# Rotating TensorE's transposes over three PSUM banks in the closing stage of a hybrid attention layer

## The chip, the cores and the metric

One Trainium2 chip, all 8 cores. Every core runs the same program on its own 128 of the 1024 tokens; nothing is exchanged between cores. The metric is the device time in microseconds of the slowest core.

## The reference

One decoder layer. The input is normalised and projected once; the columns of the projection feed two branches, and both are gated, normalised and passed through one output projection:

```python
qa, ka, va, za, qb, ckv, zb, iq, ik, iw = split_columns(rmsnorm(h, g) @ w_in)
o_a = dilated_mixture(qa, ka, va)               # branch A: 8 heads, three dilated windows, softmax
y_a = rmsnorm(o_a * silu(za), gain_a)
o_lat = indexed_sparse_attention(qb, kb, ckv, iq, ik, iw)   # branch B: 8 heads, top 256 keys per query,
o_b = einsum('bshc,hcd->bshd', o_lat, w_uv)                 # values are the shared latent ckv (128 wide)
y_b = rmsnorm(o_b * silu(zb), gain_b)
h = h + concat([y_a, y_b]) @ w_out              # 1024 x 1024
return rmsnorm(h, final_norm_gain)
```

## The kernel before, in words

Every engine has its program written out by hand, in one function for each engine, and they meet only at semaphores. Matrix products are made of three matmuls each: every operand is split into a high part (rounded, made by ScalarE) and a low part (the remainder, made by VectorE or GpSimd), and `three` (L827) multiplies high by high, high by low and low by high.

PSUM has 8 banks of 512 columns of float32. TensorE uses it so in the part of the kernel that matters here:

- banks 0 to 3: the scores of a head. Head i uses banks 0 and 1 where i is even, 2 and 3 where it is odd. VectorE's `mask` (L1355) reads them and increments `s_mk`.
- banks 4 and 5: **turns**. A turn (`turn`, L819) is a group of up to four 128x128 transposes on TensorE into one bank. All turns of the kernel stand in one list, `USES` (L104 to L117), 55 in all, and turn number n goes to bank 4 + n % 2 (`tbank`, L318). Each entry names the engine that frees its bank: for every turn near the change that is VectorE, which increments `s_fv`. `freed(n)` counts the increments up to turn n. Before a turn TensorE waits in `bank_free` (L807) until turn n - 2, the last user of the same bank, is freed.
- banks 6 and 7: accumulated values. Banks 2 and 3 hold the output projection's share of branch A once the scores are done; banks 6 and 0 its share of branch B; banks 0 and 1 (`B_UV`) hold the two halves of the product with w_uv.

The closing stage is the sparse branch's probabilities times values. Heads are taken in two groups (gr 0 and 1) of four, and slots (keys) in 8 tiles j. For each (gr, j), in this order:

1. TensorE: `pb_turn` (L1047), turn PB(gr, j): four transposes of probabilities `sm` into the turn's bank.
2. ScalarE: `pb_high` (L749, recorded at L564): `phi` from the bank.
3. VectorE: `pb_low` (L1408, recorded at L1141): `plo` from the bank and `phi`; this frees the bank.
4. TensorE: `pb_values` (L1051): three matmuls of 512 columns (L828 to L830) with the latent, once `s_fv` says that `plo` is there. `phi` and `plo` have four buffers (`NPB`).

TensorE runs two tiles ahead (`LAG_B`): it issues turn (gr, j), then values j - 2, and so on, strictly in this order (L1085 to L1124). The first two turns are followed by the scores of the last head. Behind turn 4 of group 0 it transposes branch A's output (turn `ya`, from `oa`): ScalarE makes `yhi` from it in four pieces (L564), VectorE `ylo` in four pieces (L1419), and that frees the bank. Behind values (0, 7) it begins the output projection of branch A (`part_a`, two steps of three matmuls), then come turn (1, 2), values (1, 0) and `uv_product(0)`. Two further turns, `yb` 0 and `yb` 1, carry branch B's output; turn (1, 7) is the last PB turn.

VectorE's order around it (L1446 to L1485): the eight `pb_low(0, j)`, with the mask of the last head behind j = 1 and `ylo` behind j = 4; then `normalise_b` twice (L1429: a reciprocal, then `zb` times it, L1435, both inputs in SBUF), `y_mean(0)`, then `pb_low(1, j)`.

ScalarE's order (L768 to L785): the eight `pb_high(0, j)`, with the last two heads' `exps` behind j = 1 and 3 and `yhi` behind j = 4; from j = 5 on each is followed by one `w_high` (L545, recorded at L554), the high part of a tile of output weights. GpSimd makes the low part of each such tile (`w_low`, L422, recorded at L427: both inputs in SBUF); after four of them it waits for `y_mean(0)` (L534 to L537). The weights' DMAs are issued by SyncE as buffers come free.

Banks 0 to 3 are read for the last time by `mask` of heads 14 (banks 0, 1) and 15 (banks 2, 3).

Of the kernel before, what the change touches and what calls it, by code (L numbers as in the profile page):

```python
# [47 lines left out]
for _w in SPLITS:  # L48
# [34 lines left out]
HEADS = HA + HB  # L83
# [20 lines left out]
USES = [(("iq",), "V"), (("ik", 0), "V"), (("ik", 1), "V"), (("ckv", 0), "A"), (("ckv", 1), "A"),  # L104
        (("kb", 0), "A"), (("kb", 1), "A"), (("kbT", 0), "V"), (("kbT", 1), "V"), (("qa",), "V")]
# [10 lines left out]
            USES.append((("yb", 0), "V"))  # L116
USES.append((("yb", 1), "V"))  # L117
USE_AT = {name: n for n, (name, _) in enumerate(USES)}


def freed(n):

    return sum(e == "A" for _, e in USES[:n + 1]), sum(e == "V" for _, e in USES[:n + 1])


def rounded(name):

    return sum(e == "V" and m[0] != "P" for m, e in USES[:USE_AT[name] + 1])

# [5 lines left out]
def hybrid_layer(nc, xt, xrows, wfirst, wkeys, wrest, cols, pos, bits, strip_in, caus_in, g_kv_in, g_ik_in,  # L135
# [18 lines left out]
    def sem(name):  # L154
        return ctx.enter_context(nc.semaphore(name))

    with ctx:
# [119 lines left out]
        psum = ctx.enter_context(nc.psum_tensor("psum", [P, 8, 512], F32))  # L277
# [3 lines left out]
        B_UV, B_A, B_B = (0, 1), (2, 3), (6, 0)  # L281
# [24 lines left out]
        s_tr, s_hi, s_fa, s_fv = sem("transposed"), sem("rounded_part"), sem("freed_by_act"), sem("freed_by_dve")  # L306
        s_chi, s_clo, s_pad, s_padv = sem("ckv_rounded"), sem("ckv_split"), sem("q_padded"), sem("v_padded")
        s_keylow = sem("keys_split")
        s_sc, s_mk, s_ex, s_pv = sem("scores"), sem("masked"), sem("exps"), sem("values")
# [6 lines left out]
        block = ctx.enter_context(nc.Block())  # L316

        def tbank(name, lanes=slice(0, P)):  # L318
            return psum[lanes, 4 + USE_AT[name] % 2, :]

        def unit_bank(n):
            return 7 - (n - 1) % 2
# [24 lines left out]
        def _(sp):  # L347
# [40 lines left out]

            sp.wait_ge(s_tr, USE_AT[("kb", 1)] + 1)
            sp.dma_start(strip[:, :], strip_in).then_inc(s_strip, 16)  # L390
            for n in range(4 * STEPS, 7 * STEPS):
                load_w(n)

            sp.wait_ge(s_tr, USE_AT[("K", HA // 2 - 1, 1)] + 1)
            sp.dma_start(h[:, :], xrows).then_inc(s_xr, 16)
# [12 lines left out]
        def _(pool):  # L408
# [91 lines left out]

            pool.wait_ge(s_fa, freed(USE_AT[("kb", 1)])[0])
            shape = [P, T, 2, ROT]
# [7 lines left out]

            pool.wait_ge(s_tr, USE_AT[("kbT", 1)] + 1)
            for q in (qahi, qalo):
# [29 lines left out]
        def _(act):  # L542
# [28 lines left out]
            def natural(dst, name, n):  # L571

                b = tbank(name)
                if n == 0:
                    return [(dst[:, NEAR:SEQ], b)]
                d = dst[:, 0:NEAR].rearrange("p (j two) -> p two j", two=2)
                return [(d[:, 1, :], b[:, 0:256]), (d[:, 0, :], b[:, 256:512])]
# [62 lines left out]
            evac("K", 0)  # L640
            highs(C_ZA, 1, 4)
            part_high(("iq",), (iqst[0:HD, :], tbank(("iq",), slice(0, HD))))
            evac("K", 1)
            highs(C_ZA, 4, 5)
# [25 lines left out]
            for n in range(2):  # L670
                bank_copy(("ckv", n), ckvT[:, n * 512:(n + 1) * 512], tbank(("ckv", n)), scale=kvcol[:, 0:1])
# [132 lines left out]
        def _(pe):  # L804
            te = nc.tensor

            def bank_free(name):  # L807
                n = USE_AT[name]
                if n < 2:

                    pe.wait_ge(s_fea, T // 2 + 1)
                    pe.wait_ge(s_ms, 2)
                    return
                if USES[n - 2][1] == "A":
                    pe.wait_ge(s_fa, freed(n - 2)[0])
                else:
                    pe.wait_ge(s_fv, freed(n - 2)[1])

            def turn(name, tiles):  # L819
                bank_free(name)  # L820
                b = tbank(name)
                for j, v in enumerate(tiles):
                    ins = te.matmul(b[0:v.shape[1], j * P:(j + 1) * P], v, ident[:, :], start=True, stop=True,  # L823
                                    is_transpose=True)
                ins.then_inc(s_tr, 1)
# [126 lines left out]
            for n in range(2):  # L952

                name = ("kb", n)
                bank_free(name)
                pe.wait_ge(s_fa, freed(USE_AT[("ckv", 1)])[0])
                for j in range(4):
                    t = 4 * n + j
                    ins = te.matmul(tbank(name)[:, j * P:(j + 1) * P], ckvT[:, t * P:(t + 1) * P], uk2[:, :],
                                    start=True, stop=True)  # L960
                ins.then_inc(s_tr, 1)
# [112 lines left out]
            def uv_product(gr):  # L1074
                pe.wait_ge(s_ol, gr + 1)
                if gr == 0:
                    pe.wait_ge(s_uv, 16)
                    pe.wait_ge(s_mk, HEADS)
                for n in range(GH):
                    c = (GH * gr + n) * HD  # L1080
                    ins = te.matmul(psum[:, B_UV[gr], n * P:(n + 1) * P], olat[:, n * P:(n + 1) * P],  # L1081
                                    uv[:, c:c + P], start=True, stop=True)
                ins.then_inc(s_uvd, 1)
# [16 lines left out]
            for j in range(T):  # L1100
                pb_turn(1, j)
                pb_values(0, T - LAG_B + j) if j < LAG_B else pb_values(1, j - LAG_B)
                if j == UV_J:
                    uv_product(0)
                for n in PART_A[j]:
                    part_a(n)
                if j == YB_J:
                    pe.wait_ge(s_ob, 1)
                    y_turn(("yb", 0), ob, (0, 1))
# [5 lines left out]
            pe.wait_ge(s_fv, freed(USE_AT[("yb", 0)])[1])  # L1115
            out_part(0, 1, (4,))
            uv_product(1)
            out_part(0, 1, (5,))
            pe.wait_ge(s_ob, 2)
# [442 lines left out]
```

## Time and profile before

| | us |
|---|---|
| median of 2 timed runs | 217.28 |
| lowest, highest | 216.77, 217.79 |
| profiled execution, slowest core | 216.83 |
| its span, first to last instruction (core 5) | 215.0 |
| spans of the 8 cores | 213.2 to 215.0 |
| mean granted TensorE clock of the cores | 0.990 to 0.997 |

The profile comes from one execution; its views are given for core 5, the slowest. A span is counted from the core's first instruction, so the profiled execution's own time is 1.8 us more than the span. Idle time of an engine is written in brackets in the timeline, with what ended it. "x4" in a timeline row is four instructions merged; the time is then of all four.

### The profile page before, as it was taken

How to read it: one execution, taken by the hardware profiler on the slowest of the kernel's cores; microseconds unless marked ns; L12 is line 12 of the kernel's file. 1: busy time of each engine (PE TensorE's matmuls, PEld its weight loads, DVE VectorE, ACT ScalarE, POOL GpSimd, SP SyncE). 2: the span in 40 equal slices, each digit the busy share in tenths (PEclk: the TensorE clock that was granted, in tenths of full speed). 3: DMA queues.
4: the chain of work that ended last, by engine and by line, in shares of the span. 5: the costliest groups of instructions: out<-in, count | busy, mean ns of one | idle time of the engine just before them, and what ended most of it. 6: DMA issues, size and time to landing. Idle time of an engine off the chain costs nothing. (4 is left out here: it accounts for less than half of the span.)

```text
span 215.0 us, 3364 instructions; the slowest of 8 cores (213.2 to 215.0 us)
## 1 busy us (share of the span) xinstructions
PE 196.0 (91%) x1122; PEld 169.5 (79%) x1122; DVE 166.0 (77%) x374; ACT 135.4 (63%) x280; POOL 117.6 (55%) x138
## 2 busy tenths in 40 slices
PE   0599999999899999989999999999999998899980
PEld 0498999999689989858787888889898976688750
DVE  4578999684389999999999996749998785935452
ACT  2679999168685857426456246857677887744232
POOL 2224440539928898999999955335652203862011
PEclk9999999999999999999999999999999999999996
DMA  4999896814830672894722730000741200710002
GB/s 77 270 305 312 226 291 182 216 57 80 209 104 2 122 224 60 186 264 159 199 87 75 205 115 0 5 0 0 213 131 49 93 5 3 136 59 0 5 0 98
DMA packets 13681, 25.91 MB, mean 121 GB/s; under 512 B 2272, under 2 KB 3424, under 8 KB 13664
## 3 DMA queue, kind: packets, MB, share of 16 engines
q1 hardware_dynamic: 13664, 25.70, 43.7%
q8 instruction: 9, 0.15, 0.3%
q14 instruction: 8, 0.07, 0.1%
HBM read 25.17 MB, written 0.52 MB: 119 GB/s over the span
## 5 line engine op out<-in xcount | busy, mean ns | idle before, releaser
L427 POOL TENSOR_TENSOR wlo<-wraw,whi 128x512 fp32r<-128x512 f32 x56 | 73.5, 1343 | 34.2 <-ACT whi L554 32.4
L828 PE MATMUL psum<-whi,uhi 128*128 128x512 f32 (+1 forms) x128 | 50.3, 393 | 0.8 <-POOL wlo L427 0.8
L829 PE MATMUL psum<-wlo,uhi 128*128 128x512 f32 (+1 forms) x128 | 49.0, 383 | 0.0
L830 PE MATMUL psum<-whi,ulo 128*128 128x512 f32 (+1 forms) x128 | 49.0, 383 | 0.0
L554 ACT ACTIVATE whi<-wraw 128x512 fp32r<-128x512 f32 (+1 forms) x62 | 35.9, 619 | 12.7 <-DMA wraw<-wrest 12.6
L1299 DVE TENSOR_SCALAR_CACHE_REDUCE hits<-score,cand 128x1024 uint8<-128x1024 f32 x31 | 39.4, 1270 | 0.0
L828 PEld LDWEIGHTS psum<-whi,uhi 128*128 128x128 f32 x128 | 24.3, 189 | 6.0 <-POOL wlo L427 2.4
L830 PEld LDWEIGHTS psum<-whi,ulo 128*128 128x128 f32 x128 | 24.2, 189 | 4.0
L829 PEld LDWEIGHTS psum<-wlo,uhi 128*128 128x128 f32 x128 | 24.3, 190 | 3.5
L469 POOL TENSOR_TENSOR flo<-fraw,fhi 128x516 fp32r<-128x516 f32 x8 | 10.6, 1320 | 19.9 <-ACT fhi L591 19.9
L1141 DVE TENSOR_TENSOR plo<-psum,phi 128x512 fp32r<-128x512 f32 x16 | 10.9, 690 | 8.7 <-PE psum L830 7.5
L564 ACT ACTIVATE phi<-psum 128x512 fp32r<-128x512 f32 x16 | 9.4, 597 | 8.5 <-PE psum L823 8.4
L828 PE MATMUL psum<-fhi,uhi 128*128 128x256 f32 (+1 forms) x50 | 14.3, 287 | 0.5 <-POOL flo L469 0.4
L830 PE MATMUL psum<-fhi,ulo 128*128 128x256 f32 (+1 forms) x50 | 14.1, 281 | 0.0
L829 PE MATMUL psum<-flo,uhi 128*128 128x256 f32 (+1 forms) x50 | 14.0, 280 | 0.0
L823 PEld LDWEIGHTS psum<-ident,sm 128*128 128x128 f32 x64 | 8.4, 172 | 5.0 <-issue 4.4
L1364 DVE CUSTOM_DVE_ANT_0 sm_a<-psum,strip 128x768 f32<-128x768 f32 x8 | 7.6, 958 | 6.1 <-PE psum L830 5.9
L823 PE MATMUL psum<-ident,sm 128*128 128x128 f32 x64 | 10.0, 281 | 2.3 <-DVE plo L1141 2.0
L1018 PE MATMUL psum<-va,pt 128*128 128x128 f32 x96 | 12.0, 275 | 0.0
L1018 PEld LDWEIGHTS psum<-va,pt 128*128 128x128 f32 x96 | 11.4, 192 | 0.1
L1364 DVE CUSTOM_DVE_ANT_0 sm<-psum,score 128x1024 f32<-128x1024 f32 x8 | 9.6, 1221 | 2.2 <-PE psum L998 2.1
L526 POOL TENSOR_TENSOR klo<-kraw,khi 128x512 fp32r<-128x512 f32 (+1 forms) x8 | 8.0, 1016 | 5.7 <-ACT kraw L569 5.6
(234 smaller groups left out, 459.0 us busy)
## 6 DMA issues: line engine op xcount, KB each, us to landing
wraw<-wrest SPq DMA_DIRECT2D x56, 256.0 KB, 3.7
xraw<-xt SPq DMA_DIRECT2D x7, 512.0 KB, 7.6
fraw<-wfirst SPq DMA_DIRECT2D x8, 258.0 KB, 5.7
wraw<-wkeys SPq DMA_DIRECT2D x6, 224.0 KB, 6.4
xraw<-xt SPq DMA_DIRECT2D x2, 256.0 KB, 5.0
caus<-caus SPq DMA_DIRECT2D x1, 512.0 KB, 5.8
h<-xrows SPq DMA_DIRECT2D x1, 512.0 KB, 5.5
fgain<-fgain SPq DMA_DIRECT2D x1, 512.0 KB, 6.5
```

What stands on the lines that cost most here:

```text
L427: g.tensor_tensor(split_of(c, 1)[:, k, 0:CHUNK_W[c]], raw, hi, ALU.subtract).then_inc(s_wlo, 1)
L469: g.tensor_tensor(flo[:, k, :], fraw[:, k % NX, :], fhi[:, k, :].bitcast(F32), ALU.subtract)\
L554: a.activation(split_of(c, 0)[:, k, 0:CHUNK_W[c]], raw, ACT.Copy).then_inc(s_whi, 1)
L564: ins = a.activation(dst, src, ACT.Copy, **({"scale": scales[n]} if scales else {}))
L823: ins = te.matmul(b[0:v.shape[1], j * P:(j + 1) * P], v, ident[:, :], start=True, stop=True, is_transpose=True)
L828: te.matmul(dst, xh, wh, start=first, stop=False, **kw)
L829: te.matmul(dst, xh, wl, start=False, stop=False, **kw)
L830: return te.matmul(dst, xl, wh, start=False, stop=last, **kw)
L1018: ins = te.matmul(values_a(head), pt[:, head % 2, j * P:(j + 1) * P], va[:, j, head * HD:head * HD + P], start=(j == 0), stop=(j == TA - 1))
L1141: ins = v.tensor_tensor(dst, src, hi.bitcast(F32), ALU.subtract)
L1299: return v.tensor_scalar(hits[:, :], score[:, :], threshold, None, ALU.is_ge, ALU.add, accum_out=cnt[:, 0:1])
L1364: v.tensor_tensor_reduce(out=dst, in0=score_banks(i)[:, 0:n], in1=(strip if i < HA else score)[:, :], scale=-SCALE, scalar=3e38, op0=ALU.a ...
```

## The change

From turn PB(0, 0) on (number 36 of `USES`) the turns rotate over three banks, 4, 5 and 1, and no longer over two. Where a turn stood behind the turn two places earlier, it now stands behind the one three places earlier. The first turn in bank 1, PB(0, 2), has no turn ahead of it there: it waits for the mask of head 14 (`s_mk` at 15), which is the last to read bank 1. The second `uv_product` writes bank 1, so it waits, in addition to what it waited for, for the last turn that used bank 1, `yb` 0. No instruction of work is added, removed or moved. The banks, with the turn whose release each one waits for:

| turn | bank before, waits for | bank after, waits for |
|---|---|---|
| PB(0,2) | 4, PB(0,0) | 1, mask of head 14 |
| PB(0,3) | 5, PB(0,1) | 4, PB(0,0) |
| PB(0,4) | 4, PB(0,2) | 5, PB(0,1) |
| ya | 5, PB(0,3) | 1, PB(0,2) |
| PB(0,5) | 4, PB(0,4) | 4, PB(0,3) |
| PB(0,6) | 5, ya | 5, PB(0,4) |
| PB(0,7) | 4, PB(0,5) | 1, ya |
| PB(1,0) | 5, PB(0,6) | 4, PB(0,5) |
| PB(1,1) | 4, PB(0,7) | 5, PB(0,6) |
| PB(1,2) | 5, PB(1,0) | 1, PB(0,7) |
| PB(1,3) to PB(1,7) | 4 and 5 in turn, PB(1,1) to PB(1,5) | 4, 5, 1, 4, 5, PB(1,0) to PB(1,4) |
| yb 0 | 5, PB(1,6) | 1, PB(1,5) |
| yb 1 | 4, PB(1,7) | 4, PB(1,6) |

```diff
+FIRST_PB = USE_AT[("PB", 0, 0)]
+TURN_BANKS = [4 + n % 2 for n in range(FIRST_PB)]
+TURN_BANKS += [(4 + FIRST_PB % 2, 4 + (FIRST_PB + 1) % 2, 1)[(n - FIRST_PB) % 3] for n in range(FIRST_PB, len(USES))]
+
+def user_before(n):
+    return max((m for m in range(n) if TURN_BANKS[m] == TURN_BANKS[n]), default=None)
...
         def tbank(name, lanes=slice(0, P)):
-            return psum[lanes, 4 + USE_AT[name] % 2, :]
+            return psum[lanes, TURN_BANKS[USE_AT[name]], :]
...
-                if USES[n - 2][1] == "A":
-                    pe.wait_ge(s_fa, freed(n - 2)[0])
+                m = user_before(n)
+                if m is None:
+                    pe.wait_ge(s_mk, HEADS - 1)
+                elif USES[m][1] == "A":
+                    pe.wait_ge(s_fa, freed(m)[0])
                 else:
-                    pe.wait_ge(s_fv, freed(n - 2)[1])
+                    pe.wait_ge(s_fv, freed(m)[1])
...
                 if gr == 0:
                     pe.wait_ge(s_uv, 16)
                     pe.wait_ge(s_mk, HEADS)
+                else:
+                    pe.wait_ge(s_fv, freed(max(m for m in range(len(USES) - 1) if TURN_BANKS[m] == B_UV[1]))[1])
```

## Rows read from the trace of the kernel before

**Rows 1.** The page: busy time of TensorE, and the chain that ended last.

```profile
PE 196.0 (91%) x1122; PEld 169.5 (79%) x1122; DVE 166.0 (77%) x374; ACT 135.4 (63%) x280; POOL 117.6 (55%) x138
...
PE 35%; DVE 4%; issue 3%; ACT 2%; POOL 0%; POOLq 0%; DVEq 0%; ACTq 0%
```

**Rows 2.** Waits from 165 us on: who waited for whom, total us, times, longest.

```profile
PE psum L823 <- DVE plo L1141: 2.0, 3, 1.1
...
PE psum L823 <- DVE ylo L1419: 0.3, 1, 0.3
```

**Rows 3.** Timeline of TensorE: start us, us, instruction [idle before it <- releaser].

```profile
173.77 0.63 PE L823 MATMUL psum<-ident,sm 128*128 128x128 f32 x4 [0.21 <-DVE plo L1141]
...
178.72 0.71 PE L823 MATMUL psum<-ident,sm 128*128 128x128 f32 x4 [0.77 <-DVE plo L1141]
...
182.09 0.47 PE L828 MATMUL psum<-phi,chi 128*128 128x512 f32 x1
...
182.87 0.60 PE L823 MATMUL psum<-ident,sm 128*128 128x128 f32 x4
...
186.07 0.39 PE L829 MATMUL psum<-wlo,yhi 128*128 128x512 f32 x1
186.30 0.40 PE L830 MATMUL psum<-whi,ylo 128*128 128x512 f32 x1
187.77 0.63 PE L823 MATMUL psum<-ident,sm 128*128 128x128 f32 x4 [1.07 <-DVE plo L1141]
188.15 0.48 PE L828 MATMUL psum<-phi,chi 128*128 128x512 f32 x1
```

**Rows 4.** Timeline of VectorE in the same stretch.

```profile
172.93 1.29 DVE L1141 TENSOR_TENSOR plo<-psum,phi 128x512 fp32r<-128x512 f32 x2
...
175.27 0.69 DVE L1141 TENSOR_TENSOR plo<-psum,phi 128x512 fp32r<-128x512 f32 x1
...
179.17 1.12 DVE L1419 SCALAR_TENSOR_TENSOR ylo<-psum,gains,yhi 128x128 fp32r<-128x128 f32 x4 [0.59 <-ACT yhi L564]
...
183.13 0.69 DVE L1141 TENSOR_TENSOR plo<-psum,phi 128x512 fp32r<-128x512 f32 x1 [0.48 <-PE psum L830]
...
186.93 1.29 DVE L1141 TENSOR_TENSOR plo<-psum,phi 128x512 fp32r<-128x512 f32 x2
```

**Rows 5.** Timeline of ScalarE in the same stretch.

```profile
177.99 1.14 ACT L564 ACTIVATE yhi<-psum,gains 128x128 fp32r<-128x128 f32 x4 [0.21 <-PE psum L823]
...
181.25 0.60 ACT L564 ACTIVATE phi<-psum 128x512 fp32r<-128x512 f32 x1 [0.60 <-PE psum L823]
181.75 0.62 ACT L554 ACTIVATE whi<-wraw 128x512 fp32r<-128x512 f32 x1
182.43 0.60 ACT L564 ACTIVATE phi<-psum 128x512 fp32r<-128x512 f32 x1
```

**Rows 6.** Timelines: VectorE beside GpSimd in the closing stage, and VectorE without it.

```profile
172.51 0.42 DVE L1383 TENSOR_TENSOR oa<-oa,za 128x256 f32<-128x256 f32 x1
...
183.94 1.34 DVE L1435 TENSOR_TENSOR zb<-zb,rden 128x256 f32<-128x256 f32 x1
...
185.52 1.29 DVE L1435 TENSOR_TENSOR zb<-zb,rden 128x256 f32<-128x256 f32 x1
...
182.45 2.54 POOL L427 TENSOR_TENSOR wlo<-wraw,whi 128x512 fp32r<-128x512 f32 x2 [0.43 <-ACT whi L554]
```

**Rows 7.** Timelines of VectorE and GpSimd about 85 us.

```profile
85.19 1.76 DVE L1305 TENSOR_TENSOR clo<-proji,chi 128x1024 fp32r<-128x1024 f32 x1
...
84.58 1.30 POOL L427 TENSOR_TENSOR wlo<-wraw,whi 128x512 fp32r<-128x512 f32 x1
...
85.83 2.28 POOL L427 TENSOR_TENSOR wlo<-wraw,whi 128x512 fp32r<-128x512 f32 x1
```

**Rows 8.** Windows: busy us (instructions) of PE, PEld, DVE, ACT, POOL; clock, DMA share, GB/s.

```profile
177.00:181.00 4.00, 2.93 (x19) 2.14 (x18) 2.45 (x6) 3.04 (x9) 0.27 (x1) 1.00 0.00 0
...
208.90:215.00 6.10, 0.00 (x0) 0.00 (x0) 2.26 (x6) 1.73 (x5) 0.55 (x1) 0.68 0.22 86
```

## The prediction, on record before the changed kernel ran

> **What bounds the kernel now.** I read the page first. TensorE is busy for 196.0 us of 215.0, and the chain that ended last names it far ahead of every other engine [rows 1]. So a change is worth what it takes out of TensorE's idle time, as long as nothing else becomes late in its place. Next I read the waits of the closing stage. TensorE stands before a turn (L823) three times for `plo`, 2.0 us together, and once for `ylo`, 0.3 us [rows 2]. The timeline gives the places: turn (0,2) at 173.77, turn (0,5) at 178.72 with 0.77 idle, turn (0,6), which is the one that waits for `ylo`, and turn (1,2) at 187.77 with 1.07 idle [rows 3]. The other seven cores show the same four stalls, so what core 5 gains all gain. From turn (1,2) to the end of TensorE's work its stream has no further wait of note.
>
> The idle time in brackets is too small for a sum. Matmuls of 512 columns follow each other at 0.23 us, though each is recorded at 0.40 (186.07 and 186.30, [rows 3]); so the place where turn (1,2) could have started is 186.53, and it lost 1.24 us. Counted so (0.17 more than the bracket has) the four places lose about 0.37, 0.95, 0.47 and 1.24 us, 3.0 in all.
>
> **The change part by part.** No instruction is added or removed; only waits change. The stages in which the bank was the limit now run until the next thing is late. I follow the order on the trace's clock. TensorE's prices: a turn takes 0.38 us (187.77 to 188.15), a values step 0.78 (182.09 to 182.87) [rows 3]. From the end of a `plo` to the turn that it releases pass 0.15 us (172.93 and 0.69 give 173.62, the turn starts at 173.77) [rows 3, 4].
>
> *Turn (0,2) to `ya`.* The mask of head 14 was done before the row at 172.51 on the same engine [rows 6], so the new wait of turn (0,2) costs nothing and it starts at 173.40. Then come three pairs of turn and values; values (0,2) need the `plo` of 175.27, which is free at 175.27 + 0.69 + 0.15 = 176.11 [rows 4], just where TensorE arrives (173.40 + 2 x 1.16 + 0.38 = 176.10). VectorE is busy with the last mask ahead of that `plo`, and none of this moves. Turn `ya` starts at 176.11 + 0.78 = 176.89. It takes 0.60, and ScalarE begins `yhi` 0.08 later, at 177.57, where it was 177.99 [rows 5].
>
> *Turns (0,5), (0,6).* Turn (0,5) now waits for the `plo` of tile 3, the next on VectorE behind 175.27, done by about 176.65: no wait, start 177.27 in place of 178.72. Turn (0,6) waits for `plo` 4 and no longer for `ylo`; it starts at 178.4.
>
> *Turn (0,7): a new stall.* TensorE arrives at 177.27 + 2 x 1.16 = 179.6, but this turn now stands behind `ya`. `yhi` takes 1.14, `ylo` follows 0.04 later and takes 1.12 [rows 4, 5]: 177.57 + 1.14 + 0.04 + 1.12 = 179.87, and with 0.15 the turn starts at 180.02. So 0.45 of the stall comes back here. A stalled turn of these tiles takes 0.71 to its end (178.72, [rows 3]), then 0.10, `phi` 0.60 and 0.10 (182.43 to 183.13, [rows 4, 5]): `plo` 7 starts at 181.53, where it was 183.13.
>
> *Turns (1,0) to (1,2).* Values (0,5) wait 0.16 for their `plo` behind `ylo` and start at about 180.65. From there TensorE is free to run: 0.78 for these, then turn, values, turn, values (2.32), `part_a` (6 x 0.233 = 1.40) and turn (1,2) (0.38): it would reach values (1,0) at 185.53; before it was 188.15. The bank would allow this. What is late next is `plo` of (1,0), because VectorE does `normalise_b` twice ahead of it.
>
> *`normalise_b`, where the size is decided.* The two multiplications of 128x256 take 1.34 and 1.29 us, while `oa` times `za`, the same size, took 0.42 [rows 6]. GpSimd's pair of weight tiles ends at 182.45 + 2.54 = 184.99, and the first multiplication ends 0.29 us behind it, at 185.28. About 85 us the same is seen from both sides: `clo`, issued at 85.19, lasts until 1.07 us after GpSimd's tile has ended at 85.88, and the next tile, issued at 85.83, takes 2.28 in place of 1.30 [rows 7]. So two such instructions don't run together: the later one waits for the earlier, and at a handover the one that has waited goes first.
>
> Hence the phase against GpSimd counts. ScalarE can issue `phi` 5 1.04 after 177.57, at 178.61; a `w_high` follows 0.50 behind, takes 0.62, and GpSimd starts 0.08 after it (181.25, 181.75, 182.45; [rows 5, 6]): 178.61 + 0.50 + 0.62 + 0.08 = 179.81. Its tiles follow at 1.25: 181.06 and 182.31, the last one until 183.60. The first multiplication comes 0.81 after `plo` 7 starts (183.13 to 183.94), at 182.34. That is 0.03 us behind the tile of 182.31. I take it as it comes out: it waits until 183.60 and ends at 183.89. The fourth tile was ready and runs behind it until 183.56 + 1.29 + 0.29 = 185.14; the second multiplication ends 0.29 later, 185.43. `plo` (1,0) starts 0.12 later (186.81 to 186.93), at 185.55, and values (1,0) at 185.55 + 0.69 + 0.15 = 186.39. Gain: 188.15 - 186.39 = 1.76 us.
>
> The page "SBUF — State Buffer" of the Trainium skill, in its section "Who interferes with whom", states this as a rule: a VectorE instruction with two SBUF inputs and a GpSimd instruction that reads SBUF hold one port pair by an exclusive lock, first come, first served. The 1.34 us against 0.42 agree. Without the rule one would price both multiplications at 0.42, and the sum would be the 2.6 us of the first rival.
>
> *Behind that* TensorE's stream had no wait for a bank, so nothing more is gained, and what is gained is kept only if the next waits have room. Turns (1,3) on wait for older tiles than before: nothing. `uv_product(0)` needs ScalarE's latent copy, which follows values (0,7), itself 1.6 us earlier. `uv_product(1)`'s new wait for `yb` 0 costs nothing: the `out_part` in front of it waits for the same release already, and without that cover it would cost what `ylo` takes for two pieces at most, some 0.6 us by half of the row of four [rows 4]. The tail (norms, last DMAs) follows TensorE's end unchanged. Bounds of the whole: at most 2.6 us, by TensorE's own arrival; at least 0.38, worked out below as the second rival.
>
> Sum on the profiled execution: 216.83 - 1.76 = 215.07, say 215.1. That execution lies 0.45 below the median shown, 217.28, of two runs 1.0 apart; I keep 215.1 and let the range reach up.
>
> **The rivals.**
>
> *The multiplication gets in first.* If it is issued 0.1 us earlier relative to GpSimd, it runs at the handover at 182.35 and ends at 182.64, the second waits only for the tile that ends at 183.90 and ends at 184.19, `plo` (1,0) is done at 185.0, and TensorE reaches values (1,0) at its own 185.53. Gain 2.62, time 214.2. For it: the margin is 0.03 us, less than the 0.05 by which my latencies scatter. Against it: the sum as it stands.
>
> *The stall only moves from the turn to the values.* If VectorE comes to `normalise_b` no earlier than before, `plo` (1,0) still ends at 187.62, and values (1,0) start at 187.77: the gain is 0.38 and the time 216.45. For it: VectorE was the releaser of every stall. Against it: VectorE is idle 0.59 and 0.48 us before its instructions in this stretch, waiting for ScalarE and TensorE [rows 4], so it follows them.
>
> *Slower: the clock falls.* TensorE's granted clock is 1.00 in the stretch with its worst stalls, and 0.68 in the last 6.1 us, in which TensorE does nothing [rows 8]. If the new pattern of stalls (0.45, 0.16 and up to 0.9 in front of values (1,0)) let it fall to the 1.2 GHz level, every microsecond of its stream would cost one more, by the ratio of the two levels (no row here shows it at work on the lower); it decides once more than about 1.8 us of TensorE's work runs at that level, and 4 us of it would give 216.83 - 1.76 + 4 = 219.1. Against it: the stalls become shorter and fewer, and the longer ones of before left the clock at 1.00.
>
> *The change doesn't do what it says* (a wait left out or a bank still shared): the table of banks shows every turn behind an older release except turn (0,7), so I give this nothing of its own.
>
> **How the numbers follow.** The forecast (gain 1.5 to 2.0) 0.45; the multiplication first (2.3 to 2.8) 0.33; only moved (0.2 to 0.6) 0.10; something between these 0.08; slower 0.04. The range goes from 213.9 (the first rival less some run-to-run scatter) to 216.8 (the second rival and 0.35 of scatter). All but the clock's case lie within 2% of before, which is 4.3 us and about what a measurement of this kernel can tell from no change: faster by over 2% 0.02, within 0.95, slower by over 2% 0.03.
>
> **What would show it.** In the changed profile: turns (0,2), (0,5), (0,6) and (1,2) with no idle time for `plo` or `ylo` before them; a stall of about 0.3 to 0.45 at turn (0,7), ended by `ylo`; the first multiplication of `normalise_b` 1.6 us long or so, ending 0.29 behind a GpSimd tile; values (1,0) idle until `plo`; and from there the same spacing to the end, everything 1.8 us earlier. If the first multiplication takes 0.3 to 0.5 and values (1,0) start without idle time, the first rival holds. If values (1,0) start less than 0.8 us earlier, my picture of VectorE's queue is wrong, and if any stretch before 208 shows a clock under 1.00, the last one.

## The result, and the profile after

| | before | changed |
|---|---|---|
| median us (runs) | 216.77 (10) | 214.45 (11) |
| profiled execution, slowest core | 216.83 | 214.86 |
| its span | 215.0 (core 5) | 213.1 (core 1) |
| spans of the 8 cores | 213.2 to 215.0 | 211.2 to 213.1 |

The ratio of changed to before is 0.9905, 95% interval 0.9877 to 0.9932: 2.1 us less (0.0095 x 216.8; the interval is 1.5 to 2.7 us, and the two medians lie 2.3 apart). So the gain is clear of the noise, and smaller than the 2% that the prediction set for "faster". The forecast was 215.1 with 1.76 us gained.

The page, as in [rows 1]:

```profile
PE 195.4 (92%) x1122; PEld 170.1 (80%) x1122; DVE 165.9 (78%) x374; ACT 135.5 (64%) x280; POOL 117.4 (55%) x138
...
PE 38%; DVE 3%; issue 3%; ACT 1%; POOL 0%; POOLq 0%; DVEq 0%
```

The same work in a shorter span, with more of the chain on TensorE. The waits from 165 us on, for TensorE, in the changed kernel. Its lines stand lower by 9 to 15: 836 is the old 823, 841 to 843 the old 828 to 830, 1156 the old 1141, 1434 the old 1419, 1450 the old 1435, and on ScalarE and GpSimd 573, 563 and 436 are the old 564, 554 and 427. The kernels of the experiments differ from one of the two by a line or two.

```profile
PE psum L841 <- DVE plo L1156: 0.7, 1, 0.7
```

This is all that is left of [rows 2]. No turn waits for `plo` or `ylo` in the list; one values step does. The timeline of TensorE shows the places, first three rows of before (the start of the stage, turn `ya`, the start of the last matmul):

```profile
171.60 1.04 PE L823 MATMUL psum<-ident,sm 128*128 128x128 f32 x8
...
177.36 0.60 PE L823 MATMUL psum<-ident,oa 128*128 128x128 f32 x4
...
208.46 0.39 PE L830 MATMUL psum<-whi,ylo 128*128 128x512 f32 x1
```

and the changed kernel:

```profile
171.72 1.04 PE L836 MATMUL psum<-ident,sm 128*128 128x128 f32 x8
...
173.53 0.60 PE L836 MATMUL psum<-ident,sm 128*128 128x128 f32 x4
...
176.96 0.60 PE L836 MATMUL psum<-ident,oa 128*128 128x128 f32 x4
177.39 0.64 PE L836 MATMUL psum<-ident,sm 128*128 128x128 f32 x4
...
179.51 0.40 PE L843 MATMUL psum<-phi,clo 128*128 128x512 f32 x1
180.05 0.72 PE L836 MATMUL psum<-ident,sm 128*128 128x128 f32 x4
180.56 0.50 PE L841 MATMUL psum<-phi,chi 128*128 128x512 f32 x1
...
185.02 0.60 PE L836 MATMUL psum<-ident,sm 128*128 128x128 f32 x4
186.28 0.47 PE L841 MATMUL psum<-phi,chi 128*128 128x512 f32 x1 [0.67 <-DVE plo L1156]
...
206.51 0.39 PE L843 MATMUL psum<-whi,ylo 128*128 128x512 f32 x1
```

Read it against [rows 3]. The stage begins at 171.72 here and at 171.60 in the trace of before, so 0.12 is to be taken off every time here before it is compared. Turn (0,2) follows without idle time at 173.53, turn (0,5) at 177.39 where it was 178.72, turn (1,2) at 185.02 where it was 187.77. Turn (0,7) at 180.05 starts 0.54 after the last matmul ahead of it and not 0.23: the new stall behind `ya`, 0.31 us, too short to get a bracket. And the 1.07 us in front of turn (1,2) have become 0.67 in front of values (1,0).

VectorE and GpSimd in the same stretch, timelines of each:

```profile
178.78 1.13 DVE L1434 SCALAR_TENSOR_TENSOR ylo<-psum,gains,yhi 128x128 fp32r<-128x128 f32 x4 [0.47 <-ACT yhi L573]
179.82 1.28 DVE L1156 TENSOR_TENSOR plo<-psum,phi 128x512 fp32r<-128x512 f32 x2
181.57 0.69 DVE L1156 TENSOR_TENSOR plo<-psum,phi 128x512 fp32r<-128x512 f32 x1 [0.47 <-PE psum L843]
182.18 0.17 DVE L1448 RECIPROCAL rden<-denom 128x4 f32<-128x4 f32 x1
182.38 1.52 DVE L1450 TENSOR_TENSOR zb<-zb,rden 128x256 f32<-128x256 f32 x1
183.93 0.18 DVE L1448 RECIPROCAL rden<-denom 128x4 f32<-128x4 f32 x1
184.14 1.19 DVE L1450 TENSOR_TENSOR zb<-zb,rden 128x256 f32<-128x256 f32 x1
...
185.44 1.89 DVE L1156 TENSOR_TENSOR plo<-psum,phi 128x512 fp32r<-128x512 f32 x3
...
179.83 5.22 POOL L436 TENSOR_TENSOR wlo<-wraw,whi 128x512 fp32r<-128x512 f32 x4 [9.59 <-ACT whi L563]
```

GpSimd's four tiles now run on end. With 1.25 between starts and 1.29 for one, the third starts at 182.33 and ends at 183.62. The first multiplication was issued at 182.38, 0.05 behind that start, and ended at 183.90, 0.28 behind the tile's end. The other seven cores show the same: the first multiplication is issued 0.04 to 0.05 behind the start of the third tile. VectorE therefore reaches `plo` (1,0) at 185.44, where it was 186.93 [rows 4].

A measure that leaves out what the cores do before this stage: **the stage's length**, from the start of the first two turns (171.72 above) to the end of the last matmul record (206.51 + 0.39). For the 8 cores of each profiled run it is:

| kernel | stage, us, the 8 cores | time against before, 95% interval |
|---|---|---|
| before | 37.20 to 37.26 | |
| changed | 35.16 to 35.20 | 0.9905 (0.9877 to 0.9932) |
| e1, one turn alone | 36.80 to 36.89 | 0.9984 (0.9951 to 1.0016) |
| e2, before, GpSimd later | 35.92 to 35.98 on 4 cores, 36.17 to 36.80 on 4 | 0.9979 (0.9954 to 1.0003) |
| e3, changed, GpSimd later | 34.28 to 34.30 on 4 cores, 34.71 to 35.37 on 4 | 0.9892 (0.9847 to 0.9937) |
| e4, changed, `ya` in bank 0 | 34.26 to 34.31 | 0.9857 (0.9817 to 0.9898) |
| e5, three banks up to turn (1,1) | 35.61 to 35.65 | 0.991 (223.67 of 225.73) |
| e7, weights one tile earlier | 34.68 to 34.72 | 0.988 (223.04 of 225.73) |
| e8, as e4 | 34.28 to 34.31 | 0.985 (222.40 of 225.73) |
| e9, changed again | 35.18 to 35.23 | 0.990 (223.54 of 225.73) |

The change shortens the stage by 2.0 to 2.1 us on every core (2.04 in the median), which agrees with the 2.1 of the times. Some executions show a lower mean granted clock and take longer, and those of the last four kernels and of before beside them did (0.90 to 0.97, some 4% longer), so their medians are set against before's 225.73 of that time, without an interval, whereas the intervals above leave such executions out. In their traces the granted clock is 1.00 from 180 us to TensorE's last matmul on every core, and the changed kernel's stage (e9) is 35.2 us again, so their stage lengths can be set beside the others.

### The profile page after: what moved, and what is told of

It is laid out like the page before. It is cut to its first block and busy times, and to the rows that moved or that the text cites. A ratio compares the mean times of both kernels' runs of the same rounds, so it can differ in the third digit from the quotient of the medians.

```text
span 213.1 us, 3365 instructions; the slowest of 8 cores (211.2 to 213.1 us)
## 1 busy us (share of the span) xinstructions
PE 195.4 (92%) x1122; PEld 170.1 (80%) x1122; DVE 165.9 (78%) x374; ACT 135.5 (64%) x280; POOL 117.4 (55%) x138
## 5 line engine op out<-in xcount | busy, mean ns | idle before, releaser
L723 ACT ACTIVATE sm<-sm,shift 128x1024 f32<-128x1024 f32 x8 | 9.2, 1151 | 2.7 <-DVE shift L1379 2.7
```

## The experiments

The theory: TensorE waited for a bank, and behind that wait VectorE was late as well. With three banks TensorE gains only as far as VectorE comes forward too, and VectorE is held up by `normalise_b`, whose two multiplications each end just behind a GpSimd tile. The rivals: the bank itself was the limit; the multiplications are long of themselves.

**e1. One turn alone.**

```diff
-TURN_BANKS = [4 + n % 2 for n in range(FIRST_PB)]
-TURN_BANKS += [(4 + FIRST_PB % 2, 4 + (FIRST_PB + 1) % 2, 1)[(n - FIRST_PB) % 3] for n in range(FIRST_PB, len(USES))]
+TURN_BANKS = [4 + n % 2 for n in range(len(USES))]
+TURN_BANKS[USE_AT[("PB", 1, 2)]] = 1
```

> The kernel before, with turn PB(1,2) alone moved to bank 1. Theory (VectorE is late behind the bank): the 1.07 us of idle time in front of turn (1,2) goes, but nothing moves plo (1,0), so values (1,0) wait for it in its place; TensorE reaches them 0.38 us earlier than before at most, and the time falls by 0.2 to 0.5 us. Rival (the bank was the limit): the whole stall of 1.24 us is gained.

Timeline of TensorE in e1, core 0:

```profile
188.56 0.40 PE L843 MATMUL psum<-whi,ylo 128*128 128x512 f32 x1
188.80 0.60 PE L836 MATMUL psum<-ident,sm 128*128 128x128 f32 x4
190.04 0.47 PE L841 MATMUL psum<-phi,chi 128*128 128x512 f32 x1 [0.64 <-DVE plo L1156]
```

The turn starts without idle time and the stall stands behind it. The stage loses 0.41 us (37.23 to 36.82 in the median of the cores), not 1.24. Of the largest of the four stalls only a third was the bank's. The times don't show a gain of this size: 0.9984, with an interval that includes 1.

**e5. The rest alone.** Three banks up to turn (1,1), then two.

```diff
+FIRST_TWO = USE_AT[("PB", 1, 2)]
...
-TURN_BANKS += [(4 + FIRST_PB % 2, 4 + (FIRST_PB + 1) % 2, 1)[(n - FIRST_PB) % 3] for n in range(FIRST_PB, len(USES))]
+TURN_BANKS += [(4, 5, 1)[(n - FIRST_PB) % 3] for n in range(FIRST_PB, FIRST_TWO)]
+TURN_BANKS += [4 + (n - FIRST_TWO) % 2 for n in range(FIRST_TWO, len(USES))]
```

> The changed kernel with three banks only up to turn PB(1,1); from turn PB(1,2) on it is banks 4 and 5 again, so turn (1,2) waits for plo (1,0) as before. Theory: VectorE's part of the gain is unchanged, and only the overlap of turn (1,2) with that wait is lost: the stall moves back from values (1,0) to turn (1,2), TensorE's stream ends 0.38 us later than in the changed kernel, 1.6 to 1.7 us earlier than before. Together with e1 (0.40) that makes the whole 2.04. Rival (the three banks matter throughout group 1 as well): further stalls behind turn (1,2), and less than 1.4 us gained.

Timeline of TensorE in e5, core 4:

```profile
193.09 0.39 PE L845 MATMUL psum<-whi,ylo 128*128 128x512 f32 x1
194.61 0.63 PE L838 MATMUL psum<-ident,sm 128*128 128x128 f32 x4 [1.13 <-DVE plo L1158]
195.00 0.48 PE L843 MATMUL psum<-phi,chi 128*128 128x512 f32 x1
```

The stall is back in front of turn (1,2), longer than before (1.13 against 1.07), and yet the stage is 1.6 us shorter: 37.23 to 35.63. With e1's 0.41 that is 2.01 of the 2.04. Behind turn (1,2) the third bank gives nothing: no further stall appears there with two.

**e2, e3. GpSimd out of the way of VectorE.** In e2 the kernel before, in e3 the changed one:

```diff
-            lows(C_OUT1, 0, 4)
             y_rstd(0)
-            lows(C_OUT1, 4)
+            lows(C_OUT1)
```

> The kernel before, two banks as they were, but GpSimd waits for y_mean(0) ahead of its first four tiles of the second half of the output weights and no longer behind them, so no GpSimd instruction runs beside normalise_b. Theory (the two multiplications are long because they wait for GpSimd's tiles): they take 0.42 us each in place of 1.34 and 1.29, plo (1,0) starts near 185.1 in place of 186.93, turn (1,2) follows part_a without a stall, and the time falls by 1.1 to 1.3 us with no bank added. Rival (they are long of themselves, by their broadcast operand): 1.3 us each, no gain.

> The changed kernel with the same move on GpSimd as in e2. Theory: the multiplications take 0.42 each, plo (1,0) starts near 183.6 in place of 185.44, the 0.67 us of idle time before values (1,0) goes, and TensorE reaches them at its own 185.37: 0.9 us faster than the changed kernel, 2.9 less than before. Rival (the low parts of the output weights come too late for TensorE): a stall for wlo appears behind 190 us and takes the gain back.

Timeline of VectorE in e2, core 0:

```profile
182.02 0.42 DVE L1434 TENSOR_TENSOR zb<-zb,rden 128x256 f32<-128x256 f32 x1
182.48 0.18 DVE L1432 RECIPROCAL rden<-denom 128x4 f32<-128x4 f32 x1
182.69 0.43 DVE L1434 TENSOR_TENSOR zb<-zb,rden 128x256 f32<-128x256 f32 x1
```

The same instructions on the same data take 0.42 and 0.43 us with GpSimd idle, where they took 1.34 and 1.29 beside it [rows 6]. That rules out that they are long of themselves. On four cores the stage is 1.26 us shorter with two banks (37.23 to 35.97), and turn (1,2) starts without a stall. So three fifths of what three banks bring could be had on those cores without a bank. The gain of 1.1 to 1.3 us that was expected in the time did not come: the ratio is 0.9979, and its interval reaches 1.0003.

What took it back is late weights, which were expected as a rival for e3 alone and came in both, and on TensorE not as a stall for `wlo`. In e3 on core 3, first ScalarE and then TensorE:

```profile
190.91 0.63 ACT L562 ACTIVATE whi<-wraw 128x512 fp32r<-128x512 f32 x1 [1.39 <-DMA wraw<-wrest]
191.48 0.60 ACT L572 ACTIVATE phi<-psum 128x512 fp32r<-128x512 f32 x1
194.78 0.63 ACT L562 ACTIVATE whi<-wraw 128x512 fp32r<-128x512 f32 x1 [2.70 <-DMA wraw<-wrest]
195.31 1.64 ACT L572 ACTIVATE phi<-psum 128x512 fp32r<-128x512 f32 x3
...
196.74 0.50 PE L840 MATMUL psum<-phi,chi 128*128 128x512 f32 x1 [0.48 <-DVE plo L1155]
```

A raw tile of weights can be loaded only when GpSimd has done with the tile six before it. GpSimd starts later, so the last two loads do; ScalarE stands 2.70 us for one of them, and three `phi` queue up behind it in order. The four cores with the longer stage are those on which ScalarE's longest wait for a load in it is 1.8 to 2.7 us in e3 and 1.6 to 2.2 in e2; on the other four it is at most 0.4 and 0.8. The slowest core sets the time, so e2 is not measurably faster than before, and e3 (0.9892) not measurably faster than the changed kernel (0.9905), where 0.9 us were expected.

**e7. The phase of GpSimd.** The changed kernel with one number changed, the tile j from which ScalarE makes the high parts of the second half of the output weights:

```diff
-OUT1_J = 5
+OUT1_J = 4
```

> The changed kernel with ScalarE's high parts of the second half of the output weights begun one tile earlier, so that GpSimd's tiles start 0.5 us earlier against VectorE; no bank and no turn changes. Theory (the first multiplication ends 0.29 us behind the GpSimd tile it meets): the third tile ends near 183.1 in the clock of the changed kernel's trace, the first multiplication is issued near 182.7 and takes about 0.75 us in place of 1.52, plo (1,0) starts near 185.0, and TensorE's stream ends 0.4 us earlier than in the changed kernel. Rival (the length of the multiplications doesn't depend on GpSimd's phase): 1.5 and 1.2 us again, and nothing gained or, by the later phi 7, 0.3 lost.

Timelines of VectorE and GpSimd in e7, core 5:

```profile
190.76 0.73 DVE L1450 TENSOR_TENSOR zb<-zb,rden 128x256 f32<-128x256 f32 x1
191.53 0.18 DVE L1448 RECIPROCAL rden<-denom 128x4 f32<-128x4 f32 x1
191.74 1.20 DVE L1450 TENSOR_TENSOR zb<-zb,rden 128x256 f32<-128x256 f32 x1
...
187.43 5.22 POOL L436 TENSOR_TENSOR wlo<-wraw,whi 128x512 fp32r<-128x512 f32 x4 [9.10 <-ACT whi L563]
```

GpSimd's third tile ends at 187.43 + 2.50 + 1.29 = 191.22 and the multiplication at 191.49: 0.73 us in place of 1.52, where 0.75 was expected. No bank and no turn is changed. The edit moves both sides, as expected: counted from the start of the stage, GpSimd's tiles begin 0.5 us earlier, and the multiplication, behind a later `phi` 7, is issued 0.3 us later, so it meets the third tile 0.84 us behind its start and waits for the rest of it alone. The stage is 0.51 us shorter than the changed kernel's beside it (35.21 to 34.70), where 0.4 was expected.

**e4 and e8. `ya` in a bank of its own.** e9 is the changed kernel again, beside e8. Bank 0 is free between the mask of head 14 and the first `uv_product`.

```diff
+TURN_BANKS[USE_AT[("ya",)]] = 0
```

> The changed kernel with turn ya in bank 0, so that turn PB(0,7) waits for PB(0,2) and no longer for ya. Theory: the stall of 0.31 us ahead of turn (0,7) goes, but values (0,5) still start at 180.56, behind their plo; what changes is phi 7, which starts 0.27 earlier, so the first multiplication of normalise_b is issued near 182.11, ahead of GpSimd's third tile (182.33), gets in at the handover near 182.37 and takes 0.55 us in place of 1.52. TensorE reaches values (1,0) at its own 185.37, 0.9 us earlier than in the changed kernel. Rival (the first multiplication loses the handover, or the stall ahead of turn (0,7) is what counts): 0.3 us or nothing.

> The kernel of e4 again, beside the changed kernel on the same chip. Theory: TensorE's stream ends 0.9 us earlier than in the changed kernel and 2.95 earlier than before, on every core; time 0.985 to 0.988 of before. Rival (the run of e4 was lucky in its early stage): no difference from the changed kernel.

> The changed kernel as it is. Every theory: 2.04 us less than before from the first turn of the stage to TensorE's end, 0.990 of before in time.

Timelines in e4, core 6, of TensorE, VectorE and GpSimd:

```profile
180.62 0.63 PE L837 MATMUL psum<-ident,sm 128*128 128x128 f32 x4
181.43 0.50 PE L842 MATMUL psum<-phi,chi 128*128 128x512 f32 x1 [0.18 <-DVE plo L1157]
...
185.89 0.60 PE L837 MATMUL psum<-ident,sm 128*128 128x128 f32 x4
186.24 0.48 PE L842 MATMUL psum<-phi,chi 128*128 128x512 f32 x1
...
183.03 0.50 DVE L1451 TENSOR_TENSOR zb<-zb,rden 128x256 f32<-128x256 f32 x1
183.56 0.18 DVE L1449 RECIPROCAL rden<-denom 128x4 f32<-128x4 f32 x1
183.78 1.19 DVE L1451 TENSOR_TENSOR zb<-zb,rden 128x256 f32<-128x256 f32 x1
...
180.70 5.41 POOL L437 TENSOR_TENSOR wlo<-wraw,whi 128x512 fp32r<-128x512 f32 x4 [9.60 <-ACT whi L564]
```

This is the prediction's first rival, made to happen. Turn (0,7) starts on time, values (0,5) are no earlier for it (they wait for their `plo`, 0.18), but the first multiplication is issued at 183.03, ahead of the start of GpSimd's third tile (180.70 + 2.50 = 183.20). It goes at the handover at 183.24, ends at 183.53 and takes 0.50. Values (1,0) follow their turn by 0.35, with no idle time. The multiplication is issued only 0.23 us earlier than in the changed kernel (10.43 against 10.66 us behind the start of the stage), and values (1,0) come 0.92 us earlier. The stage is 34.3 us on all cores, in both runs, 0.9 shorter than the changed kernel's (35.2, and 35.2 again in e9) and 2.9 shorter than before's. The times agree: side by side the median is 1.14 us under the changed kernel's (222.40 and 223.54), and e4's ratio is 0.9857 against 0.9905, though these two intervals overlap. One line more makes a kernel whose stage is shorter than both, on every core.

## Why the prediction came out as it did

The direction, the places and the mechanism were as forecast; the size was short by 0.28 us of 2.04. In the order of its own steps, with 0.12 added to its times for the later start of the stage on this core:

- The stalls of turns (0,2), (0,5), (0,6) and (1,2): gone. Turn (0,2) was forecast at 173.52 and started at 173.53; turn (0,5) 177.39 and 177.39.
- `yhi`: forecast 177.69, measured 177.59. I had put 0.08 us between the turn and ScalarE; it was 0.03 (176.96 + 0.60 to 177.59), as it had been before (177.36 + 0.60 to 177.99), and `ya` itself started 0.05 earlier. This carried 0.10 us into everything behind it: the new stall of turn (0,7) was 0.31 and not 0.45, `plo` 7 started at 181.57 and not 181.65.
- Which way the phase falls: forecast 0.03 us behind the start of GpSimd's third tile, measured 0.05 behind. Both chains hang on `yhi`, so the error above fell out of their difference; that is also why all 8 cores fell on the same side. Still, a margin of 0.03 was less than the 0.05 by which I knew my latencies to scatter, so that the forecast had the right side was in part luck. The first multiplication took 1.52 us, the forecast had 1.55.
- The second multiplication is the term that was mis-sized: 1.19 us, forecast 1.30. I let GpSimd's fourth tile lose the whole 0.29 us that VectorE needs at a handover. The four tiles took 5.22 us, and without a hold they would take 3 x 1.25 + 1.29 = 5.04: the loss was 0.18. This and `yhi` are the two terms that make up the error at values (1,0), 0.11 and 0.10 of its 0.23 us.
- Values (1,0): forecast 186.51, measured 186.28, so 1.99 us gained and not 1.76. From there to the end nothing was gained or lost to speak of: 2.04 at the last matmul.
- The upper bound, TensorE's own arrival at values (1,0), was too low. It was put at 185.53, which is 185.65 on this trace, and would have been 185.37 (185.02 + 0.35): values (0,5) started 0.21 earlier than forecast, at 180.56, and the steps behind them took 0.07 less. So up to 2.9 us could be had and not 2.6, and e4 has them. The time didn't depend on it, as VectorE was later.
- The median of before was 216.77 and not the 217.28 of the two runs at hand; the profiled execution's 216.83 was the better base, as assumed.

The rivals: the first, at 0.33, was not what happened, but e4 shows it to be real, 0.9 us away. The second (the stall only moves) is what one turn alone does (e1: 0.41, forecast 0.38) and false for the whole, since VectorE follows the other engines here: `plo` 7 came 1.68 us forward (183.13 to 181.57 less 0.12). The clock's case didn't happen; the page of the changed kernel shows it at nine tenths or more in every slice, and the windows of the stage have 1.00.

The rule of the page "SBUF — State Buffer" of the Trainium skill ("Who interferes with whom") stood behind the largest term, and e2 tests it here: 0.42 us without a GpSimd instruction that reads SBUF beside it, 1.34 with one. `plo`, which has one input in PSUM, is not lengthened beside GpSimd (1.28 us for two at 179.82, and 1.29 for two at 172.93 without it [rows 4]).

## What to carry to other kernels

A wait for a buffer names the engine that frees it, not the size of what another buffer would give: follow what that engine does ahead of the release, as here 3.8 us between two `plo`, and expect the stall to move behind the added buffer (e1: 0.41 of 1.24). When a rotation gets a new slot, look for the user with the slowest release: it stalls whoever comes one round later, and giving it a slot of its own was worth another 0.9 us on top of 2.04. Where two engines exclude each other, work out the phase at which they meet: in e4 an instruction issued 0.23 us earlier was worth 0.9.

## What the runs showed of the hardware

At a handover between GpSimd's tiles the waiting VectorE multiplication went first each time: in e4 it ended at 183.53, and the tile behind the handover, recorded from 183.21, took 1.47 us in place of 1.29; e7 and `clo` of [rows 7] show the same. Issued 0.04 to 0.07 us after the next tile's start (the changed kernel, e5 and e9, all cores), it waited for all of that tile; issued 0.15 to 0.18 ahead of it (e4, e8), it went in before it. It ended 0.28 to 0.29 us behind the tile although it takes 0.42 alone, and cost GpSimd 0.18 for one such handover (5.22 against 5.04) and 0.37 for two (5.41 in e4). The missing 0.14 us don't grow with the size: `clo` of 128x1024 ended 1.07 behind its tile [rows 7], and an instruction of that size without GpSimd beside it (`ikdup`, before, L1276) took 1.22. Where they go was not tried; that a fixed part of the instruction ahead of its data overlaps with the wait would fit, but no run separates it.
